# Block-triangular inverse in a RWKV-7 stage: half of the turned blocks change partition halves at each level, and the identity goes into P

**Profiler page.** The page is one execution under the profiler, slowest core; times in us unless marked ns, Lnnn a source line. Parts: engine busy times, 40 slices in busy tenths (PEclk is TensorE's granted clock), DMA queues, the critical chain, the costliest instruction groups (busy, mean ns, idle before and its releaser), DMA issues.

```text
span 1516.0 us, 27556 instructions
## 1 busy us (share of the span) xinstructions
PE 1451.8 (96%) x11926; PEld 1107.7 (73%) x11926; DVE 731.1 (48%) x1287; ACT 511.1 (34%) x878; POOL 134.8 (9%) x263
## 2 busy tenths in 40 slices
PE   6999999999999999999999999999999899989997
PEld 6998998989899999998879997876333333333332
DVE  4683756749347555554454434554233233223325
ACT  5542423424346455554444334432110110101003
POOL 6010020201020000000000000011111010110100
PEclk9999999999999999999999999999999999999998
DMA  6642322424356544445655516683999999999996
GB/s 206 206 129 96 120 89 89 139 72 137 112 190 204 168 150 129 141 157 203 221 168 166 166 56 206 231 336 128 417 421 421 421 421 420 422 421 421 422 413 226
DMA packets 159615, 351.01 MB, mean 232 GB/s; under 512 B 13616, under 2 KB 111498, under 8 KB 135050
## 3 DMA queue, kind: packets, MB, share of 16 engines
q1 hardware_dynamic: 159498, 349.30, 62.4%
HBM read 347.18 MB, written 2.10 MB: 230 GB/s over the span
## 4 chain that ended last, share of the span: by engine, by line
PE 87%; DMA 6%; DVE 3%; issue 2%; ACT 1%; SPq 0%; DVEq 0%; ACTq 0%
PE banks L853 23%; PE banks L1377 13%; PE banks L1217 11%; PE banks L848 8%; PE banks L1237 6%; PE banks L1411 6%; DMA expert_unit<-in_moe_w_down_dram 5%; PE banks L1453 3%; PE banks L1005 1%; PE banks L1349 1%; PE banks L1262 1%; PE banks L1285 1%; DVE hidden_lo_chunks L2021 1%; PE banks L988 1%; PE banks L1180 1%
## 5 line engine op out<-in xcount | busy, mean ns | idle before, releaser
L1377 PE MATMUL banks<-expert_unit,pair_entries 128*64 128x512 f32 x1024 | 244.5, 623 | 23.1 <-issue 23.1
L853 PE MATMUL banks<-hidden_lo_chunks,piece 128*128 128x256 f32 x928 | 264.5, 285 | 0.0
L1617 ACT CAST piece<-arena_fixed 128x1024 fp32r<-128x1024 f32 (+1 forms) x160 | 164.0, 1036 | 190.4 <-PE banks L853 154.9
L2041 DVE TENSOR_TENSOR piece<-arena_fixed,piece 128x1024 fp32r<-128x1024 f32 (+1 forms) x160 | 190.5, 1213 | 59.0 <-ACT piece L1617 58.5
L1377 PEld LDWEIGHTS banks<-expert_unit,pair_entries 128*64 128x64 f32 x1024 | 74.0, 142 | 165.5 <-issue 165.5
L853 PE MATMUL banks<-hidden_hi_high_chunks,piece 128*128 128x256 f32 x928 | 181.5, 294 | 2.7 <-DVE piece L2041 2.2
L853 PE MATMUL banks<-hidden_hi_low_chunks,piece 128*128 128x256 f32 x928 | 180.9, 293 | 0.2 <-DVE piece L2041 0.2
L853 PEld LDWEIGHTS banks<-hidden_lo_chunks,piece 128*128 128x128 f32 x928 | 179.7, 194 | 0.0
L2303 DVE TENSOR_TENSOR loop_split<-arena_fixed,loop_split 128x2048 fp32r<-128x2048 f32 x48 | 107.9, 2289 | 109.3 <-ACT loop_split L1783 109.3
L853 PEld LDWEIGHTS banks<-hidden_hi_high_chunks,piece 128*128 128x128 f32 x928 | 146.2, 194 | 12.0 <-issue 8.3
L2559 DVE TENSOR_TENSOR arena_phases<-arena_phases,banks 128x512 f32<-128x512 f32 x128 | 81.8, 681 | 143.9 <-PE banks L1453 143.9
(11 more groups left out here) (405 smaller groups left out, 2086.9 us busy)
## 6 DMA issues: line engine op xcount, KB each, us to landing
expert_unit<-in_moe_w_gate_dram SPq DMA_DIRECT2D x64, 1024.0 KB, 22.9
expert_unit<-in_moe_w_up_dram SPq DMA_DIRECT2D x64, 1024.0 KB, 25.1
expert_unit<-in_moe_w_down_dram SPq DMA_DIRECT2D x56, 1024.0 KB, 22.9
arena_fixed<-in_w_in_dram SPq DMA_DIRECT2D x23, 2048.0 KB, 8.7
arena_fixed<-in_wk_mem_dram SPq DMA_DIRECT2D x8, 2048.0 KB, 9.0
arena_fixed<-in_wv_mem_dram SPq DMA_DIRECT2D x8, 2048.0 KB, 8.1
arena_fixed<-in_w_out_dram SPq DMA_DIRECT2D x8, 2048.0 KB, 8.0
arena_fixed<-in_wq_mem_dram SPq DMA_DIRECT2D x8, 2048.0 KB, 8.0
```

Source lines behind the costliest of these rows:

```text
L853: mm = pe.matmul(b[:, half * T:half * T + T], w(w_)[:, k % 8, :], hidden_x(x_, c), start=c + t == 0, stop=c == NC - 1 and t == 2)
L1377: mm = pe.matmul(bank[b][o, :].rearrange("p (g n) -> p g n", g=2), hs_pair[:, c, o], gate_up_unit(i(e))[:, :, c % (NC // 2), :], start=c = ...
L1617: nc.scalar.copy(piece_half(p, 0), raw_piece(p)).then_inc(piece_hi, 1)
L2041: V.tensor_tensor(piece_half(p, 1), raw_piece(p), piece_half(p, 0).bitcast(F32), ALU.subtract)\
```

**Starting point.**

- median of 3 runs: 1515.1 us (1512.62 to 1518.37)
- profiled execution, its own time: 1517.84 us
- its span: 1516.0 us
- mean granted TensorE clock: 0.982
- PE busy: 1451.8 us (96%)
- PEld busy: 1107.7 us (73%)
- DVE busy: 731.1 us (48%)
- ACT busy: 511.1 us (34%)
- POOL busy: 134.8 us (9%)

**Reference program.**

```python
def rwkv7_scan(r, w, k, v, kk, a):
    def step(S, inp):
        r_t, w_t, k_t, v_t, kk_t, a_t = inp
        sa = jnp.einsum("bhij,bhj->bhi", S, -kk_t)
        S = (S * w_t[:, :, None, :] + sa[..., None] * (kk_t * a_t)[:, :, None, :]
             + v_t[..., None] * k_t[:, :, None, :])
        return S, jnp.einsum("bhij,bhj->bhi", S, r_t)
    ...
    _, y = lax.scan(step, jnp.zeros((B, H, N, N), jnp.float32), xs)
```

**Patch.** The turned inverse no longer stays in place. At each level the places k < 4 change their partition half (`side`), so that half of X1's matmuls go straight and half crossed, in the order 0, 4, 1, 5, ..., and into two banks (6 and 7) instead of one; at level 5 all go straight. VectorE adds the identity to P as it takes it out of PSUM, so X1 and X0 come out of PSUM as the whole new inverse: VectorE copies X1, ScalarE copies X0. The transposes of keys (trb) and values (trv), before after levels 1, 2 and 3, now stand around level 5: the keys' after P's product, the values' after X1's. The gaps after level 5's P and X1 change from 3 and 2 steps to 0 and 5.

```diff
@@ -421,26 +421,33 @@
         act_c = Progress(sem("act_params"), ["tm"])
 
         LV = range(1, 6)
+
+        def side(lv, k):
+            return (k + (lv - 1) * (k < 4)) % 2
+
+        def rows_of(head, turned):
+            return HEADS[(head + turned) % 2]
+
+        def place_of(lv, k):
+            return k // 2 * 2 + (side(lv, k) if lv else k % 2)
         pe_rw = Progress(sem("pe_rwkv"), [
             k for g in range(NGRP) for k in
             [("ss", g), ("wa", g), ("sb", g), ("bon", g), ("G", g, 0), ("G", g, 1), ("AK", g)]
-            + [k for lv in LV for k in [("P", g, lv), ("X", g, lv, 0), ("X", g, lv, 1)][:None if lv < 5 else 1]
-               + [("X", g, 5, 1)] * (lv == 5)
-               + {1: [("trb", g, 0)], 2: [("trb", g, 1)], 3: [("trv", g)]}.get(lv, [])]
+            + [k for lv in LV for k in [("P", g, lv)] + ([("X0", g, lv), ("X1", g, lv)] if lv < 5 else
+                                                         [("trb", g, 0), ("trb", g, 1), ("X1", g, lv), ("trv", g)])]
             + [k for c in range(NCH) for k in
                [("Z", g, c), ("U", g, c)] + ([("S", g, c)] if c < NCH - 1 else []) + [("Y", g, c)]]
             + [("mean", g), ("g", g), ("vb", g)]])
         act_rw = Progress(sem("act_rwkv"), [
             k for g in range(NGRP) for k in
             [("sq1", g), ("th", g), ("exp", g)]
-            + [k for lv in LV for k in [("Ps", g, lv)]
-               + {1: [("trb", g, 0)], 2: [("trb", g, 1)], 3: [("trv", g)]}.get(lv, [])]
+            + [("X0", g, lv) for lv in LV[:-1]] + [("trb", g, 0), ("trb", g, 1), ("trv", g)]
             + [("Zs", g, c) for c in range(NCH)] + [("ys", g), ("sq2", g)]])
         dve_rw = Progress(sem("dve_rwkv"), [
             k for g in range(NGRP) for k in
             [("kx2", g), ("ssm", g), ("mix", g), ("kn", g), ("D", g), ("bon", g), ("hat", g), ("tI", g), ("AB", g, 0),
              ("AB", g, 1), ("X0", g), ("AK", g)]
-            + [("X", g, lv, i) for lv in LV for i in range(2) if lv < 5 or i]
+            + [k for lv in LV for k in [("Ps", g, lv), ("X1", g, lv)]]
             + [k for c in range(NCH) for k in
                ([("Us", g, c), ("S", g, c)] if c < NCH - 1 else [("Us", g, c)])]
             + [("yc", g), ("ve", g), ("vn", g), ("out", g)]])
@@ -569,7 +576,7 @@
         def by_half(f):
             return f // 2 % 2, f % 2 + f // 4 * 2
 
-        GAPS = [32] * FIRST + ([16, 22, 10, 9] + [3, 0] * 4 + [3, 2] + [3] * 12 + [4, 5, 20]) * NGRP + [30]
+        GAPS = [32] * FIRST + ([16, 22, 10, 9] + [3, 0] * 4 + [0, 5] + [3] * 12 + [4, 5, 20]) * NGRP + [30]
         GAPS.append(32 * NW - sum(GAPS))
 
         def raw_unit(n):
@@ -982,50 +989,54 @@
                         pe.wait_ge(*pool_rw.at(("AM", g, 1, 1)))
                     else:
                         pe.wait_ge(*pool_rw.at(("AM", g, lv)))
-                        pe.wait_ge(*dve_rw.at(("X", g, lv - 1, 0)))
+                        pe.wait_ge(*act_rw.at(("X0", g, lv - 1)))
                     for k in range(8):
-                        for r, o in SIDES[k % 2]:
-                            mm = pe.matmul(b2(2 + k % 2, 8)[o, k // 2, :], AM[r, k // 4, k % 4, :],
-                                           X[r, 0, k // 4, k % 4, :], start=True, stop=True)
+                        s, at = side(lv, k), place_of(lv - 1, k)
+                        for head in range(2):
+                            r = rows_of(head, 0)
+                            mm = pe.matmul(b2(2 + s, 8)[rows_of(head, s), k // 2, :], AM[r, k // 4, k % 4, :],
+                                           X[r, 0, at // 4, at % 4, :], start=True, stop=True)
                     mm.then_inc(*pe_rw.mark(("P", g, lv)))
+                    if lv == 5:
+                        for tt in range(NT):
+                            for k, c, pi in pairs(tt):
+                                for j in range(2):
+                                    for r in HEADS:
+                                        at = (2 * k + j) * CH
+                                        mm = pe.matmul(bank[4 + tt][r, at:at + CH], BK[r, j, pi, chunk(c)],
+                                                       ident[r, r], start=True, stop=True)
+                            mm.then_inc(*pe_rw.mark(("trb", g, tt)))
                     gap()
-                    pe.wait_ge(*act_rw.at(("Ps", g, lv)))
+                    pe.wait_ge(*dve_rw.at(("Ps", g, lv)))
                     if lv > 1:
-                        pe.wait_ge(*dve_rw.at(("X", g, lv - 1, 1)))
+                        pe.wait_ge(*dve_rw.at(("X1", g, lv - 1)))
                     else:
                         pe.wait_ge(*dve_rw.at(("AK", g)))
+                        pe.wait_ge(*pool_rw.at(("X0", g, 1)))
                     if lv < 5:
                         for k in range(8):
-                            for r, o in SIDES[k % 2]:
-                                mm = pe.matmul(b2(4 + k % 2, 8)[o, k // 2, :], X[r, 1, k // 4, k % 4, :],
-                                               Ps[r, k // 4, k % 4, :], start=True, stop=True)
-                        mm.then_inc(*pe_rw.mark(("X", g, lv, 0)))
-                    for k in range(8):
-                        for r in HEADS:
-                            mm = pe.matmul(b2(7, 8)[r, k, :], Ps[r, k // 4, k % 4, :], X[r, 1, k // 4, k % 4, :],
-                                           start=True, stop=True)
-                    mm.then_inc(*pe_rw.mark(("X", g, lv, 1)))
-                    gap()
-                    if lv < 3:
-                        tt = lv - 1
-                        if tt:
-                            pe.wait_ge(*act_rw.at(("trb", g, 0)))
-                        for k, c, pi in pairs(tt):
-                            for j in range(2):
-                                for r in HEADS:
-                                    at = (2 * k + j) * CH
-                                    mm = pe.matmul(bank[6][r, at:at + CH], BK[r, j, pi, chunk(c)],
-                                                   ident[r, r], start=True, stop=True)
-                        mm.then_inc(*pe_rw.mark(("trb", g, tt)))
-                    if lv == 3:
-                        pe.wait_ge(*act_rw.at(("trb", g, 1)))
+                            s, at = side(lv, k), place_of(lv, k)
+                            for head in range(2):
+                                r = rows_of(head, s)
+                                mm = pe.matmul(b2(4 + s, 8)[rows_of(head, 0), k // 2, :], X[r, 1, k // 4, k % 4, :],
+                                               Ps[r, at // 4, at % 4, :], start=True, stop=True)
+                        mm.then_inc(*pe_rw.mark(("X0", g, lv)))
+                    for k in (0, 4, 1, 5, 2, 6, 3, 7):
+                        s, at = side(lv, k), place_of(lv, k)
+                        for head in range(2):
+                            r, o = rows_of(head, s), rows_of(head, side(min(lv + 1, 5), k))
+                            mm = pe.matmul(b2(6 + k // 4, 8)[o, k % 4, :], Ps[r, at // 4, at % 4, :],
+                                           X[r, 1, k // 4, k % 4, :], start=True, stop=True)
+                    mm.then_inc(*pe_rw.mark(("X1", g, lv)))
+                    if lv == 5:
                         for c in range(NCH):
                             for pi in range(2):
                                 for r in HEADS:
                                     at = (2 * c + pi) * CH
-                                    mm = pe.matmul(bank[6][r, at:at + CH], z[r, 4 + pi, chunk(c)], ident[r, r],
+                                    mm = pe.matmul(bank[2][r, at:at + CH], z[r, 4 + pi, chunk(c)], ident[r, r],
                                                start=True, stop=True)
                         mm.then_inc(*pe_rw.mark(("trv", g)))
+                    gap()
 
                 for c in range(NCH):
                     tt, c2 = divmod(c, 2)
@@ -1033,7 +1044,7 @@
                     if c:
                         pe.wait_ge(*dve_rw.at(("S", g, c - 1)))
                     else:
-                        pe.wait_ge(*dve_rw.at(("X", g, 5, 1)))
+                        pe.wait_ge(*dve_rw.at(("X1", g, 5)))
                         pe.wait_ge(*act_rw.at(("trv", g)))
                     if c:
                         for pi in range(2):
@@ -1666,17 +1677,17 @@
                 gap()
                 gap()
                 for lv in LV:
-                    act.wait_ge(*pe_rw.at(("P", g, lv)))
-                    nc.scalar.copy(odd_even(Ps), two_banks(2, 4 * CH))\
-                        .then_inc(*act_rw.mark(("Ps", g, lv)))
                     gap()
-                    if lv < 3:
-                        act.wait_ge(*pe_rw.at(("trb", g, lv - 1)))
-                        nc.scalar.copy(BKt[:, 2 * lv - 2:2 * lv].rearrange("p a b c d -> p (a b c d)"), bank[6][:, :])\
-                            .then_inc(*act_rw.mark(("trb", g, lv - 1)))
-                    if lv == 3:
+                    if lv < 5:
```

(30 more changed lines are left out.)

**After the run.** The edit cost 0.55% of the run time.

| | median | range | runs |
|---|---|---|---|
| kernel before | 1515.5 us | 1512.1 to 1518.4 | 14 |
| with the change | 1524.5 us | 1518.5 to 1529.0 | 14 |

The ratio is 1.0055, with a 95% interval of 1.0044 to 1.0067: the change costs 9 us. The profiled execution of the changed kernel took 1529.0 us, its span is 1527.2 us.

What follows compares the result with a forecast made beforehand. It took TensorE to bound the stage: matmul time removed against idle time added. Terms of -6.7, +4.0 and +5 us gave +2.3, taken as +1 us: 1516 us, range 1509.5 to 1521.5.

Steps and rivals of the forecast that it cites:

- The gain of the crossing: Turned product, levels 1 to 4: half its blocks crossed, 16 levels fall by about 0.42 us each, 6.7 us less TensorE work.
- come back as waits: After the shortened turned products: most of the 6.7 us returns as TensorE waits, 4.0 us plus 4 to 6 us.
- waits of P's product for ScalarE's X0 copy: Start of P's product: ScalarE's copy ends after the shorter turned product, so 16 levels gain 0.17 us, not 0.42; costs 4.0 us.
- late P + I and X copies behind weight pieces: About six of 16 gaps: VectorE's piece subtraction delays P + I, ScalarE's cast delays X copies in three; 4 to 6 us.
- only move: Transposes of keys and values: they only change place; no term in the sum.
- the sum: Whole change: -6.7 us of matmul time, +4.0 and +5 us of waits, giving +2.3 us.
- The allowance that I took off: Total: since piece collisions may be partly hidden, +2.3 us was taken as +1 us.
- collisions: Weight pieces' VectorE subtractions and ScalarE casts delaying P + I and X copies, 4 to 6 us; entirely hidden in the opposite case.

**Why the prediction was wrong.**

The main cause of the 9 us is that the transposes of keys and values were moved from levels 1 to 3 to level 5. The kernel before with only that move, and with the gaps of level 5 that came with it (0 and 5 steps for 3 and 2), took 1526.0 us against 1516.3 us (ratio 1.0068, 1.0042 to 1.0094); with the transposes moved and the gaps kept it took 1523.7 us against 1517.3 us (1.0044, 1.0028 to 1.0060). With the whole change but the transposes at levels 1 to 3 again, behind P's product, and the gaps as before, it took 1516.6 us against 1517.3 us (0.9989, 0.9973 to 1.0005).

**The gain of the crossing was right in size.** The prediction took 6.7 us off the turned product, from 1.15 us a level to the 0.72 us of P's product. The profile shows 7.0 us: the turned product's busy time fell from 23.1 to 16.1 us.

**That it would come back as waits was right in its sum, not in its parts.** Forecast were 4.0 us of waits of P's product for ScalarE's X0 copy and some 5 us of late P + I and X copies behind weight pieces. Measured were 5.8 us (13 waits, most of them 0.33 us) and 2.8 us (4 waits): 8.6 us against 9, and in the second profile of the change 6.1 and 1.1 us, 7.2 in all. That one part was too small and the other too large by about as much is luck. The change without the crossing took 1524.9 us, with it 1525.5 us on the same chip: the crossing's saving and the waits that it lays bare cancel.

**The step that failed is the sentence that the key and value transposes "only move".** Their matmuls cost the same wherever they stand, 8.8 us before and 8.9 us after for the keys (the values' took 4.4 and 5.6 us, the latter in part at the lower clock). But their place has a cost, in two ways that the profiles show:

- Behind the turned product they had covered VectorE. At level 1 of the first group three subtractions of weight pieces (4.39 us) make VectorE's X0 addition late; before, it ended at 110.89 us (110.21 + 0.68) while 1.10 us of transposes ran, and P's product followed at 111.03 us without a wait. With only the transposes and these gaps moved, P's product waited 1.02 us there and 1.0 us in the last group, 2.3 us in all. I had looked at the handoff from level 4 to level 5 alone, the one of the group without transposes behind the turned product.
- TensorE's stalls with no releaser ("issue") grew from 4.9 us to 6.9 us with the change and 7.6 us with the move alone, and fell to 3.7 us with the transposes at levels 1 to 3 again. They are the smaller part, though: with one step of the projection behind each turned product they still came to 6.2 us, and that kernel took only 1.7 us more than the one before. The largest stands behind P, the keys' transposes and the turned product of level 5, which now follow each other without a step of the projection: 2.5 us in both profiles of the change, 3.1 us with the move alone. In the kernel before, no such stall stands in that group.

**A term that the sum lacked: the lower clock.** The stage spent 6.8 us at 1.2 GHz before and 23.9 us in the first profile of the change, 10.2 us in the second; about half of it is lost (an estimate). In the first profile that makes 8.5 of the 11.2 us between the two profiled spans. It varies from run to run, though, and the second profile had little of it while the change again cost 9.2 us; so it adds to the loss, and is not its main cause. Over whole runs of one chip the mean granted clock was 0.986 for the kernel before (21 runs) and 0.983 with the change (6 runs): 0.0033 x 1520 = 5 us lost at the lower level. Over all 116 runs of these kernels with a clock on record, each with its kernel's own mean, a us lost that way goes with 0.6 us of run time, so this is about 3 us of the 9. By the same slope the move alone (0.984, 6 runs) would still cost 7.7 us at an equal clock. That half of the time at the lower level is lost is also what the Trainium skill says in "TensorE: Matmul & The Clock Gate" (Terms), which puts the penalty at the time in that state times one minus the ratio of the clocks; the trace agrees in part: an X0 product took 1.13 us in that state, without the crossing, and 0.69 us otherwise, 1.6 times and not twice as long.

**The allowance that I took off went the wrong way.** The sum came to +2.3 us and the forecast to +1, since collisions might be hidden. At full clock the stage is 2.9 and 3.2 us longer in the two profiles of the change, so the sum was near, in part by luck: it held no stalls, and they added 2.0 us. The forecast of 1516 us and its upper end of 1521.5 us had no room for the clock.

**The stalls in the timeline.** Third group of the changed kernel (start, us, engine, line): turned product of level 5, first record of the values' transposes, and the rest 2.54 us later.

```profile
304.68 2.06 PE L1006 MATMUL banks<-arena_fixed,arena_phases 64*64 64x64 f32 x64
...
306.54 1.13 PE L1028 MATMUL banks<-arena_phases 64*64 64x64 f32 x32
...
307.48 0.22 PE L1036 MATMUL banks<-arena_fixed,arena_phases 64*64 64x64 f32 x1
...
310.23 1.97 PE L1036 MATMUL banks<-arena_fixed,arena_phases 64*64 64x64 f32 x31 [2.54 <-issue]
```

The same stretch by windows (us, busy time of PE, PEld, DVE, ACT, POOL with counts, PEclk, DMA share, GB/s):

```profile
304.00:307.70 3.70, 3.50 (x129) 3.40 (x129) 1.30 (x2) 1.22 (x3) 0.00 (x0) 1.00 1.11 371
307.70:310.20 2.50, 0.00 (x0) 0.00 (x0) 0.69 (x1) 0.00 (x0) 0.00 (x0) 0.89 0.71 233
310.20:316.00 5.80, 5.77 (x54) 5.36 (x54) 0.00 (x0) 0.80 (x2) 0.00 (x0) 0.50 0.02 7
```

129 matmuls in 3.7 us while a weight load keeps the DMA engines full (share 1.11), then nothing for 2.5 us, then 5.8 us at half the clock. In the kernel before the same load runs over level 5 of this group, but with 38 and 32 matmuls in 2 us each, and TensorE doesn't stop:

```profile
302.00:304.00 2.00, 2.00 (x38) 1.87 (x37) 0.07 (x1) 0.59 (x1) 0.00 (x0) 1.00 1.09 373
304.00:306.00 2.00, 2.00 (x32) 1.73 (x27) 0.69 (x1) 0.64 (x1) 0.00 (x0) 1.00 1.13 355
```

So small matmuls without a pause, under a full weight load, come before the stall. The traces show that TensorE waits there for its instructions. The eight profiles have 25 stalls of 0.8 us or more without a releaser in this stage. Within each profile the number of TensorE's instructions (matmuls, weight loads and semaphores) from one stall to the next is a whole multiple of 256, in all 17 cases (2560 and 3328 with the change). Each stall ends 1.2 to 1.6 us after a 16 KB packet of the instruction queue was through; here it ran from 307.65 to 308.81 us, and TensorE went on at 310.23 us. The Trainium skill, "Advanced Engine Details and Errata" (ISA Cache), gives a line of the instruction cache as 16 KB, 256 instructions; the packets of 16 KB and the distances of the stalls agree. The weight load has its part: in the 2 us before the packet of each of the 25 stalls the weights' queue kept the DMA engines full (share 1.06 to 1.10), and no packet that came without such a load was followed by one. That the packet is late because it queues with the weights is still argued and not shown, since no run took the load away from such a stretch.

**What stays open.** Two repairs each bring nearly everything back: the transposes at levels 1 to 3, which leaves 6.7 us of waits for ScalarE, and one step of the projection behind each turned product (1517.9 us), which leaves the transposes at level 5 and cuts the waits for ScalarE and VectorE from 8.6 to 1.8 us. So no single wait is the loss; the change spends more than the crossing saves, and the moved transposes are the part that suffices for it alone. With the transposes moved but the gaps of level 5 kept, 6.5 of the 9.7 us remained. The intervals of the two overlap, so the share of the gaps is not settled, and no run changed the gaps alone. Waits, stalls and saved matmuls explain 3 us of the change, read from the stage at full clock, and the mean clock about 3 more; some 3 us of the 9 aren't placed. Without the crossing they are as many: 5.7 of 8.7 us, with no lower mean clock (0.986).

**What to carry to other kernels.**

Work that only fills time has a place, and the place has a price: before moving it, look at what the other engines do meanwhile at each spot that it leaves, above all where they are latest, and not only at the spot that is easiest to read. When a product on the path gets shorter, the copy beside it sets the pace; a step of independent work behind it covers that copy (here that was worth 7.5 us against the change, and brought the time back to that of the kernel before, no further). Where a stall has no releaser, look at the instruction queue and at what the DMA engines do just before it. Putting large matmuls back between the runs of small ones took away the 3.1 us stall there, but others came, 6.7 us in all against 7.6.

**What the runs showed that was not expected.**

- Sixteen 64x64 products that alternate between the four quadrants take 0.65 to 0.69 us, those that stay in two quadrants 1.10 us. The Trainium skill, "TensorEngine Tiling (Array Packing)" (Key Properties), says that such tiles work in parallel; the trace agrees.
- TensorE stalls for up to 3.1 us with nothing to wait for, at the same places of a program in two profiles of it and a multiple of 256 instructions apart, each time behind a 16 KB instruction packet that came under a full weight load.
- The clock fell 2.0 us into one of these stalls (2.5 us long) and stayed at the lower level for 6.8 us; behind the same stall in the second profile it was 3.4 us.
- The granted clock of one stage varies enough between executions (10.2 and 23.9 us at the lower level for the same kernel) to carry most of the difference of two profiles. One profile each isn't enough to tell a loss by waits from a loss by clock.
